# Pooling projection from unsplit fp32 weights in a hybrid decoder layer

### Which function is being tuned?

```python
h1 = LN1(ALPHA*x + 0.5*SwiGLU_1(x))
z  = h1 @ w_in          # columns: pool 512 | q 512 | k 128 | v 128 | 2 gates x 1024
pool_z = multiscale_pool(u) per group @ w_grp * scale      # u: the pool columns
attn_o = sliding-window attention of q, k, v, with rope and sinks
m  = sigmoid(gate_A)*(pool_z @ w_pool_out) + sigmoid(gate_B)*(attn_o @ w_attn_out)
h2 = LN2(ALPHA*h1 + m @ w_out)
y  = LN3(ALPHA*h2 + 0.5*SwiGLU_2(h2))
```

### What was edited?

The four pooling units join `WHOLE`. Their matmuls take `h1` itself, 84 columns of each tile, and the raw weights. The order in which the split of a unit and the other work of a step follow each other starts at the first gate unit. TensorE's wait for the low part of `h1` moves from ahead of the pooling units to ahead of the gates. The other units are computed as before.

```diff
-WHOLE = (*range(U_K, U_POOL), U_F2 + 1)
+WHOLE = (*range(U_K, U_G), U_F2 + 1)
...
-SPLIT_FIRST = [u for u in range(U_POOL, U_B) if u != U_G + SCORE_AT]
+SPLIT_FIRST = [u for u in range(U_G, U_B) if u != U_G + SCORE_AT]
...
                         if u in WHOLE:
-                            ins = pe.matmul(psum[0:N, bank_of(name), 0:cols], x(k), raw[:, u % RING, at:at + cols],
+                            ins = pe.matmul(psum[0:x(k).shape[1], bank_of(name), 0:cols], x(k), raw[:, u % RING, at:at + cols],
                                             start=k == 0, stop=k == kn - 1)
                         else:
                             ins = by_rows(psum[0:x(k).shape[2], bank_of(name), 0:cols], u, at, x(k), k == 0, k == kn - 1)
...
             begin("pool")
-            pe.wait_ge(h1_lo_done, 2)
             for i in range(NG):
-                row_unit(U_POOL + i, ["pool"], HALF, 2 * i, KD, lambda k: x2[:, k, :, MIX0:T])
+                row_unit(U_POOL + i, ["pool"], HALF, 2 * i, KD, lambda k: h1[:, k, :])
                 if i == QT_AT:
                     wait_emptied(pe, "q")
                     transposes("qt", [q_rows[:, j * P:(j + 1) * P] for j in range(GQ)], qt_mm)
...
+            pe.wait_ge(h1_lo_done, 2)
             for i in range(2 * KD):
                 name = f"gate{i // 4}"
```

### What did one profiled run look like?

How to read it: one execution, slowest core, us unless ns; L and a number is a source line. 1 busy time by engine, 2 the same in 40 slices (tenths; PEclk the granted TensorE clock), 3 DMA queues, 4 the chain that set the end, 5 groups by cost and what they waited for, 6 DMA issues and landing times.

```text
span 347.1 us, 5407 instructions; the slowest of 8 cores (343.1 to 347.1 us)
## 1 busy us (share of the span) xinstructions
PE 332.0 (96%) x2002; PEld 276.7 (80%) x2002; DVE 277.0 (80%) x378; ACT 229.2 (66%) x342; POOL 40.3 (12%) x64
## 2 busy tenths in 40 slices
PE   5799999999999999999999999999999999999990
PEld 4699999999999999999946656678656665775990
DVE  2589777777777756677698998999999989998954
ACT  3597666766666664454346797985688887889720
POOL 0012111111151301045100800000000000000000
PEclk9599999999999999999999999999999999999997
DMA  6999999998789699766079999999399999999910
GB/s 151 313 347 334 321 314 351 330 338 276 230 241 303 253 210 361 246 183 220 11 219 299 330 340 343 325 320 328 134 296 329 335 342 342 309 331 343 311 33 32
DMA packets 28578, 95.23 MB, mean 274 GB/s; under 512 B 3772, under 2 KB 5724, under 8 KB 28484
## 3 DMA queue, kind: packets, MB, share of 16 engines
q1 hardware_dynamic: 28104, 92.65, 82.7%
q0 software_dynamic: 448, 2.23, 2.5%
HBM read 94.26 MB, written 0.61 MB: 273 GB/s over the span
## 4 chain that ended last, share of the span: by engine, by line
PE 89%; DVE 4%; DMA 2%; SPq 1%; issue 1%; ACT 0%; DVEq 0%; ACTq 0%
PE psum L1105 27%; PE psum L1104 13%; PE psum L1110 13%; PE psum L1111 12%; PE psum L1112 12%; PE psum L1102 3%; PE psum L1123 3%; DMA act<-in_x 2%; PE psum L1215 2%; DVE split_lo L753 2%; PE psum L1103 1%; PE psum L1169 1%; PE psum L1148 1%; SPq L428 1%; DVE rot_s L850 1%
## 5 line engine op out<-in xcount | busy, mean ns | idle before, releaser
L753 DVE TENSOR_TENSOR split_lo<-raw,split_hi 128x1024 fp32r<-128x1024 f32 x164 | 198.1, 1235 | 43.2 <-ACT split_hi L543 42.9
L543 ACT ACTIVATE split_hi<-raw 128x1024 fp32r<-128x1024 f32 x164 | 172.0, 1056 | 38.6 <-PE psum L1112 22.6
L1105 PE MATMUL psum<-x,split_hi 128*128 128x392 f32 x308 | 95.8, 370 | 0.0
L1104 PE MATMUL psum<-x,split_lo 128*128 128x196 f32 x308 | 80.8, 262 | 4.0 <-DVE x L1067 4.0
L1104 PEld LDWEIGHTS psum<-x,split_lo 128*128 128x128 f32 x308 | 60.3, 196 | 5.0 <-issue 5.0
L1105 PEld LDWEIGHTS psum<-x,split_hi 128*128 128x128 f32 x308 | 59.5, 193 | 0.0
L1110 PE MATMUL psum<-split_hi,x 128*68 128x512 f32 (+2 forms) x134 | 52.2, 390 | 0.2
L1111 PE MATMUL psum<-split_hi,x 128*68 128x512 f32 (+2 forms) x134 | 51.1, 381 | 0.0
L1112 PE MATMUL psum<-split_lo,x 128*68 128x512 f32 (+2 forms) x134 | 50.8, 379 | 0.0
L1105 PE MATMUL psum<-hid,split_hi 128*128 128x392 f32 x168 | 49.4, 362 | 0.0
L1104 PE MATMUL psum<-hid,split_lo 128*128 128x196 f32 x168 | 42.8, 255 | 0.0
(11 more groups left out here) (211 smaller groups left out, 360.1 us busy)
## 6 DMA issues: line engine op xcount, KB each, us to landing
raw<-in_w SPq DMA_DIRECT2D x171, 512.0 KB, 11.0
ln_rows<-in_ln_rows POOLq DMA_DIRECT2D x1, 1088.0 KB, 12.9
raw<-in_w SPq DMA_DIRECT2D x4, 256.0 KB, 8.8
act<-in_x SPq DMA_DIRECT2D x4, 196.0 KB, 6.1
consts<-in_consts POOLq DMA_DIRECT2D x1, 657.0 KB, 6.2
raw<-in_w SPq DMA_DIRECT2D x4, 128.0 KB, 5.1
out_y<-tok SPq DMA_DIRECT2D x2, 136.0 KB
grp_w<-in_grp_w POOLq DMA_DIRECT2D x1, 256.0 KB, 9.7
```

Source lines behind the costliest of these rows:

```text
L543: s.activation(split_hi[:, i % SPLITS], raw[:, u % RING], ACT.Copy).then_inc(hi_done, 1)
L753: v.tensor_tensor(split_lo[:, i % SPLITS], raw[:, unit_of(i) % RING], split_hi[:, i % SPLITS], ALU.subtract).then_inc(lo_done, 1)
L1104: pe.matmul(part, lo, x[:, 0, :], start=False, stop=False)
L1105: return pe.matmul(both, hi, x, start=False, stop=last)
```

### How fast was the old version?

| | |
|---|---|
| median time of 2 runs | 347.59 us (347.45 to 347.73) |
| profiled execution, its own time | 349.08 us |
| span of its slowest core | 347.1 us |
| TensorE matmul busy | 332.0 us, 96% |
| VectorE busy | 277.0 us, 80% |
| ScalarE busy | 229.2 us, 66% |
| splits on VectorE (L753) | 164 of 1235 ns, 198.1 us |
| splits on ScalarE (L543) | 164 of 1056 ns, 172.0 us |
| chain that ended last | TensorE 89%, VectorE 4%, DMA 2% |

### What was predicted before the run?

TensorE was taken to set the pace around the change: 1.4 us more pooling work less at most 1.1 us of closed split waits, +0.3 us on 347.6 us. Predicted 347.9 us, range 346.5 to 349.3 us.

### Faster or slower?

Run time went up by 0.64%.

The changed kernel takes 350.2 us (median of 11 runs, 349.11 to 351.4), the kernel before 347.93 us in the same measurement (10 runs, 347.45 to 348.99). The ratio is 1.0064, with a 95% interval of 1.0048 to 1.0080: slower by 1.7 to 2.8 us. The experiments further down ran on three other chips, which grant TensorE 0.81 of its full clock in stretches and are slower with every kernel, on one of them with one die behind the other in every run, so their times are compared only with the kernel before beside them.

A forecast was written before the change was run, and what follows sets the result against it.

The forecast's parts named there:

- the sum: Whole kernel: 1.4 us more TensorE work less 1.1 us of closed waits, +0.3 us on 347.6 us.
- TensorE's extra work: Four pooling units: unsplit matmuls take 1.74 us per unit instead of 1.40 us, 1.4 us more in all.
- The give-back: TensorE's two waits for VectorE, before the splits from 197.06 us, should close, giving back at most 1.1 us.
- The later weight transfers: Pooling weights' raw slots come free after their matmuls; four transfers start some 2 us later, counted as nothing.
- The way to slower that was named: Both split waits stay, as softmax moves with later scores, and delayed transfers leave about 1.5 us of wait: 350.5 us.

### Why was the prediction wrong?

The prediction was 347.9 us, in a range of 346.5 to 349.3 us: 0.3 us slower. Measured were 350.2 us and a ratio of 1.0064 (1.0048 to 1.0080), slower by 1.7 to 2.8 us. The chances, 0.98 for within 2%, were borne out; the range was too low. The step that failed is the sum: it put everything behind the merge at nothing, without a reason, and the end of the kernel grew by 1.05 us.

- **TensorE's extra work: right, 0.1 us too large.** It was taken as 4 x 0.34 = 1.4 us, from the q units, which already multiplied unsplit weights. Two pooling units now take 3.45 us, and the stage from the first q matmul to the last pooling matmul grew from 12.81 to 14.11 us, by 1.30 us.
- **The give-back: the waits closed, but for another reason, and it was too large.** Two waits of TensorE for VectorE's split, 1.1 us, were to close because VectorE would no longer be late after the softmax. They did close, and no new one came. But VectorE's softmax waits for TensorE's scores, which the extra work puts back by 1.30 us: the splits behind the softmax start 22.26 us after the first q matmul, before 22.28 us. So part of TensorE's extra work hides in waits that it had before, and the 4.9 us taken from VectorE turned into idle time. The middle as a whole grew by 0.49 us on the mean of eight cores (65.4 to 65.9 us), so 0.80 us came back. The split waits gave 0.42 us of it; on the slowest core, from which the 1.1 us were read, they gave 0.60 us, and five of the eight cores had only one such wait, of 0.5 us. The other 0.38 us came from a wait that the prediction didn't count, TensorE's for the finished v (0.5 us on the slowest core). That the middle came out near the forecast, +0.49 for +0.3 us, is partly luck: the split waits were taken too large and the other left out.
- **The later weight transfers: right.** They were counted as nothing. SyncE's transfers wait 20.5 instead of 14.8 us for unsplit units' matmuls, and TensorE waits for no transfer after that.
- **The sum: wrong, a term was missing.** The forecast of 0.3 us more, from 1.4 us of extra work less 1.1 us of waits, took everything behind the merge as unchanged. The second SwiGLU is unchanged, at 97.40 us. The end isn't: from the first store of y to the end of the span it is 6.07 us instead of 5.02 us on the mean of eight cores, and on each core at least 5.87 us where before none had more than 5.32 us. **This is the main cause, and the larger of the two terms that the traces show.** The change takes four splits out of VectorE's program. The last 8 KB of code, which the kernel before loads at 326 to 330 us under the second SwiGLU, are now loaded among the last stores, where a few store packets run behind them. With four one-column memsets put into VectorE's program, and the rest of the change as it is, the code packet went back to 330 to 336 us, the end to 4.99 us, and the mean span fell by 1.03 us on the chip where both ran (352.41 to 351.38 us). Filling up ScalarE's program alone or TensorE's alone left it among the stores.
- **The way to slower that was named (waits that stay, and late transfers, 350.5 us): its time is near the measured one, its mechanism isn't what happened.** The softmax did hang on the later scores, but the waits closed, and no transfer was waited for.

0.49 + 1.05 = 1.54 us is a little less than the interval's lower bound of 1.7 us. Between 0.1 and 1.2 us of the first chip's difference isn't located. In the two profiles, the first q matmul starts 0.3 us later on average (172.70 and 172.99 us), behind the same instructions, and with that the parts make up the difference of the mean spans, 1.83 us (344.90 and 346.73 us). But that start varies from 171.1 to 174.8 us between cores of one execution, so whether the 0.3 us belong to the change isn't shown.

Where the granted clock is 0.81 through the pooling units, as on other chips that ran the same two kernels, the cost seems to be larger. There TensorE in the kernel before waits for VectorE's splits on four cores not at all and on four for at most 0.5 us, and the middle grew by 1.66 us in one execution of each kernel. That the extra work shows in full for want of such waits is likely, but not shown by itself.

### What carries over to other kernels?

- Work taken from an engine pays back only if what others wait for comes earlier by it. Here 4.9 us of VectorE's time became idle time, as its next work hung on TensorE's scores, and 0.80 us came back only because TensorE itself came later to the same waits. Follow the chain behind each wait to its start, list all waits for that engine, and do so on more than one core: the two of 1.1 us gave 0.60 us on the core that they were read from.
- The number of instructions is itself a change: look in the DMA queues for the code packets before and after, above all near the last store, where here nothing hid them. Filling up the shortened program with a few tiny instructions tells this apart from the cost of the change itself.

### What did the runs show of the hardware?

- Code arrives in packets of 8 KB on one queue and 16 KB on another, 10 and 16 of them during one execution of either kernel. An 8 KB packet among the stores of y went with an end that is 1.05 us longer, and with it moved away the mean span fell by 1.03 us, though it took only 0.309 us itself: the store packets just behind it took 167, 285 and 214 ns, where most take 84 ns.
- Four instructions fewer on VectorE moved the last code packet from 326 to 330 us to after the last arithmetic (343 to 346 us), and with four added ones it was back at 330 to 336 us on another chip. Eight small copies added on ScalarE moved another one: the seventh of the 8 KB packets, at 199.1 us in the changed kernel (core 0), came at 175.7 us with them on the same chip. Why four instructions move it so far isn't shown.
- The granted TensorE clock stayed at full speed from 18.5 us at the latest to the end of the matmuls on the first chip; on three others it fell to 0.81 in several stretches, one of which began between 170 and 184 us, near the unsplit matmuls, in every profiled core but two cores of each kernel on one chip, where it began at about 200 us.
